# Dealing dependent beats of the dense work into different gaps between pick groups

## The edit

A beat and what it needs go to different gaps.

A function `needs(beat)` lists, for the stages mla, ret, ln, pool and finish, the beats of the same stage whose result a beat uses. When `deal` comes to a beat that needs a beat already in the gap, it closes the gap and puts the beat into the next one. The order of the beats is kept, and the loop over `level` is the same, so the level and the shares of VectorE are worked out anew from the new dealing. Stages such as in, out, q, score and topk have no entry in `needs`, and needs across stages are not looked at.

```diff
+def needs(beat):
+
+    stage, i = beat
+    kind, *a = stage
+    if kind in ("ret", "ln", "pool", "finish"):
+        return [(stage, i - 1)]
+    if kind != "mla":
+        return []
+    m = a[0]
+    nt, n = len(TILES[m]), 0
+    got = []
+    if nt <= i < 2 * nt:
+        got = [i - nt]
+    elif 2 * nt <= i < 4 * nt:
+        got = [i - 1] if i % 2 else [(i - 2 * nt) // 2 + nt, i - 1]
+    elif i < 4 * nt + 2 and i >= 4 * nt:
+        got = list(range(nt, 2 * nt))
+    elif i >= 4 * nt + 2:
+        got = [i - 1] + ([4 * nt, 4 * nt + 1] if (i - 4 * nt - 2) % 4 == 0 else [])
+    return [(stage, j) for j in got]
...
                 while left:
-                    p, v = left[0][0]
+                    (p, v), beat = left[0]
                     if gaps[i] and shares(pe + p, dve + v)[0] > level:
                         break
+                    if any(other in needs(beat) for other in gaps[i]):
+                        break
                     pe, dve = pe + p, dve + v
                     gaps[i].append(left.pop(0)[1])
```

## What the kernel has to compute

```python
def trunk_layer(x, mods, P, l, ctx):
    sh1, sc1, g1, sh2, sc2, g2 = mods
    h = rmsnorm(x, P['norm1'][l]) * (1 + sc1) + sh1
    mix, new = token_mix(h, P, l, ctx)      # mla, ret, conv, pool between two projections
    x = x + g1 * mix
    h = rmsnorm(x, P['norm2'][l]) * (1 + sc2) + sh2
    x = x + g2 * peer(h, P['peer_w_q'][l], P['peer_subkeys'][l], P['peer_u'][l], P['peer_v'][l])
    return x, new

def peer(...):
    ...
    def block(args):
        xb, eb, gb = args
        a = jnp.einsum('td,thkd->thk', xb, u_tab[eb])
        coef = gb.astype(xb.dtype) * jax.nn.gelu(a)
        return jnp.einsum('thk,thkd->td', coef, v_tab[eb])
```

## Baseline

| | before |
|---|---|
| time, median of 3 runs | 2517.97 us (2517.7 to 2520.21) |
| profiled execution, its own time | 2520.76 us |
| its span | 2519.0 us |
| busy PE / DVE / ACT / POOL | 1897.6 / 1690.5 / 558.3 / 1526.6 us |
| HBM read, mean rate | 936.55 MB, 373 GB/s |
| DMA share of the chain that ended last | 27% |

### One profiled run, no edit

How to read it: one execution, slowest core, us unless ns; L and a number is a source line. 1 busy time by engine, 2 the same in 40 slices (tenths; PEclk the granted TensorE clock), 3 DMA queues, 4 the chain that set the end, 5 groups by cost and what they waited for, 6 DMA issues and landing times.

```text
span 2519.0 us, 19520 instructions
## 1 busy us (share of the span) xinstructions
PE 1897.6 (75%) x5234; PEld 841.1 (33%) x5234; DVE 1690.5 (67%) x3772; ACT 558.3 (22%) x1378; POOL 1526.6 (61%) x1562
## 2 busy tenths in 40 slices
PE   7879888786777665696777778687677777777776
PEld 2434444442232222243332334345333223222222
DVE  0338786875999455567879667685978886554444
ACT  2422233221122002212322212422222111111111
POOL 2006565666777444666766755575677777677774
PEclk9879988898999767898888898898899999999999
DMA  9919988999999999999999999799999999999997
GB/s 339 364 45 389 404 333 291 358 382 405 409 409 409 399 373 362 360 378 406 373 406 406 379 395 407 274 368 342 374 409 409 409 409 409 396 410 409 409 410 303
DMA packets 299044, 939.90 MB, mean 373 GB/s; under 512 B 33765, under 2 KB 47433, under 8 KB 298937
## 3 DMA queue, kind: packets, MB, share of 16 engines
q0 software_dynamic: 222496, 809.28, 82.3%
q1 hardware_dynamic: 74376, 127.39, 13.8%
q10 hardware_dynamic: 2064, 2.00, 0.2%
HBM read 936.55 MB, written 2.00 MB: 373 GB/s over the span
## 4 chain that ended last, share of the span: by engine, by line
DVE 28%; DMA 27%; PE 19%; POOL 11%; issue 7%; ACT 4%; SPq 1%; DVEq 0%; ACTq 0%
DVE ubuf L2189 13%; DMA vbuf<-in_peer_v_dram,eidx 11%; PE ysum L1276 7%; DMA ubuf<-in_peer_u_dram,eidx 7%; POOL ubuf L2246 5%; POOL vbuf L2246 5%; DMA wring<-in_w_mod_dram 4%; DMA wring<-in_w_in_dram 3%; PE bank L976 3%; DVE acc L2182 3%; PE bank L1240 2%; PE bank L1199 1%; DVE scratch L2060 1%; ACT hT L1399 1%; DVE scratch L2062 1%
## 5 line engine op out<-in xcount | busy, mean ns | idle before, releaser
L1276 PE MATMUL ysum<-vbuf,diag 128*128 128x512 f32 x2364 | 1192.9, 642 | 336.8 <-DMA vbuf<-in_peer_v_dram,eidx 185.1
L2189 DVE CUSTOM_DVE_ANT_0 ubuf<-ubuf,h_bank 128x1024 f32<-128x1024 f32 x768 | 907.1, 1218 | 301.4 <-DMA ubuf<-in_peer_u_dram,eidx 285.1
L2246 POOL DMA_INDIRECT vbuf<-in_peer_v_dram,eidx x768 | 761.2, 991 | 513.1 <-PE ysum L1276 295.1
L2246 POOL DMA_INDIRECT ubuf<-in_peer_u_dram,eidx x768 | 752.1, 979 | 428.0 <-issue 197.6
L1276 PEld LDWEIGHTS ysum<-vbuf,diag 128*128 128x128 f32 x2364 | 445.4, 202 | 1037.6 <-issue 543.7
L1663 ACT ACTIVATE act_dot<-dot 128x4 f32<-128x4 f32 x192 | 39.4, 205 | 1160.3 <-DVE dot L2189 1158.2
L2182 DVE SCALAR_TENSOR_TENSOR acc<-vbuf,coef,acc 128x1024 f32<-128x1024 f32 x171 | 219.4, 1283 | 65.7 <-DMA vbuf<-in_peer_v_dram,eidx 54.9
L1674 ACT ACTIVATE diag<-ident,coef 128x128 f32<-128x128 f32 x591 | 201.6, 393 | 223.9 <-DVE coef L2194 169.0
L976 PE MATMUL bank<-wring,hT 128*128 128x512 f32 (+1 forms) x424 | 192.4, 605 | 31.1 <-DMA wring<-in_w_in_dram 21.6
L976 PEld LDWEIGHTS bank<-wring,hT 128*128 128x128 f32 x424 | 82.9, 199 | 135.0 <-issue 92.0
L915 PE MATMUL bank<-wring,cond 128*32 128x512 f32 x256 | 70.7, 788 | 43.0 <-DMA wring<-in_w_mod_dram 43.0
(11 more groups left out here) (295 smaller groups left out, 1306.8 us busy)
## 6 DMA issues: line engine op xcount, KB each, us to landing
wring<-in_w_mod_dram SPq DMA_DIRECT2D x68, 512.0 KB, 15.4
wring<-in_w_in_dram SPq DMA_DIRECT2D x40, 512.0 KB, 12.5
wring<-in_w_out_dram SPq DMA_DIRECT2D x30, 512.0 KB, 11.6
ubuf<-in_peer_u_dram,eidx POOLq DMA_INDIRECT x768, 10.2
vbuf<-in_peer_v_dram,eidx POOLq DMA_INDIRECT x768, 10.2
wring<-in_peer_w_q_dram SPq DMA_DIRECT2D x24, 512.0 KB, 11.2
ubuf<-in_w_mod_dram SPq DMA_DIRECT2D x16, 512.0 KB, 11.6
wring<-in_w_in_dram SPq DMA_DIRECT2D x28, 256.0 KB, 12.4
```

Of the source, the lines that this page charges most:

```text
L1276: mm = pe.matmul(ysum[:, b, :], diag[:, (n - 1) % DIAGS, :], vbuf[:, pick % V_SLOTS, 512 * b:512 * b + 512], start=first and r == rows[0], ...
L2189: dve.tensor_tensor_reduce(ubuf[:, n % U_SLOTS, :], ubuf[:, n % U_SLOTS, :], h2_bank[:, :, :].rearrange("p b n -> p (b n)"), 1.0, 0.0, ALU ...
L2246: pool.indirect_dma_start(buf[:, n % slots, :], None, rows, bass.IndirectOffsetOnAxis(eidx[:, t % 2, p:p + 1], 0))\
```

## Forecast, written ahead of the run

The row fetch bounds an undisturbed lookup at 409 GB/s; in two-tile mixers, engines waiting for each other starve it. 28 us gained less 6 us for packing gives 22 us: 2518 - 22 = 2496 us, range 2462 to 2524.

## Measured

The kernel needs nearly the same time, 0.46% less.

The change makes the kernel a little faster: 2508.07 us (median of 7 runs, 2503.72 to 2511.59) against 2518.58 us (7 runs, 2517.51 to 2526.62), a ratio of 0.9954 with a 95% interval of 0.994 to 0.9968, or 10.5 us. The profiled execution has a span of 2509.7 us against 2519.0 us.

What follows compares the result with a forecast made beforehand.

Steps and rivals of the forecast that it cites:

- waits taken away: Gain where the DMA is below its rate: six tenths of 46.9 us of TensorE waits, 28 us, comes off the end.
- closer packing: Mixers spread over more of the 29 gaps pack the rest closer; just ahead of the first two-tile mixers, 6 us cost.
- waits between beats of one gap starve the row fetch in the two-tile mixers: Two-tile mixers: engines wait for each other, slots come free late, the fetch falls from 409 to 301 and 272 GB/s.
- four TensorE waits: Before probabilities' transposes (15.8, 6.7 us), latents' (10.1 us) and a normalised tile's (14.3 us); 46.9 us in all.
- The way to the other side: Lookup 0's level rises, 20 to 30 us of work lands in full gaps, waits merely move: about 2530 us; slower 0.20.

## Review

### Why the prediction was right in sign and range, and wrong in both terms

Predicted were 2496 us (2462 to 2524), measured 2508.07 us. The sum was a gain of 28 us from waits taken away less 6 us for closer packing; the measured sum is a gain of 46 us less 36 us. That the time lies in the range is in part luck: the gain was 18 us larger than forecast and the price 30 us larger, and the two misses work against each other and leave 12 us.

**The main cause.** Taking producer and consumer apart, into more gaps, speeds up the two-tile mixers of lookups 0 and 3 by 21 and 24 us above what the rows of their groups take; the gaps that this uses up are missing to the work around them, in all three lookups that were dealt anew, and that costs 36 us. With the rule in lookups 0 and 3 alone the kernel took 2497.68 us (0.9914 of before), with the rule in lookup 2 alone 2536.66 us (1.0068).

**That waits between beats of one gap starve the row fetch in the two-tile mixers: right.** Their rate rose from 331 to 379 and from 344 to 399 GB/s, where the fetch runs at 409 undisturbed. With the rule in these two lookups alone the kernel took 2497.68 us. With the same two stretches of 13 gaps, but the dependent beats put back together and the spare gaps left empty, the stretches took 12.5 and 19.9 us longer and the kernel 2526.06 us. So the larger number of gaps alone gives only 7.4 and 2.5 of the 19.9 and 22.4 us that the rule won in these stretches; the rest came with the distance of producer and consumer and the smaller gaps that go with it. The Trainium skill, page "Perfetto Trace Analysis", section "Roofline", says that a kernel whose matrix and memory utilization are both low is bound by stalls and dependencies. The trace agrees in part: in lookup 0's mixers neither was low, with TensorE busy 94.41 of 123.2 us and the DMA at 331 GB/s, but neither was at its limit, and the change brought both up, to 114.46 of 143.0 us and 379 GB/s.

**The gain, forecast at six tenths of four TensorE waits (46.9 us), or 28 us: too small.** The stretches gained 45.7 us. The step that failed is the gauge. The four waits did not all go: those for the probabilities did (15.8 and 6.7 us), and the one for a normalised tile fell from 14.3 to 3.6 us, but it lies behind the mixers (at 1713 us) and not in them. Ahead of the transposes of the latents 8.3 of 10.1 us stayed in lookup 0, and another 6.2 us came in lookup 3. The latents are ready there in time; TensorE waits for a PSUM bank that VectorE's retention step, a beat of the same gap, has still to empty. The change looks only at results within one stage, not at banks, so it leaves such a pair together. In lookup 0's mixers TensorE waited 28.7 us in all before and 26.9 us after, or 3.2 and 2.1 us a group, while a group fell from 13.7 to 11.0 us. VectorE's waits inside a gap, of which the prediction counted none, were part of the matter: its wait for the attention scores, 16.7 us in lookup 3's mixers, is gone. The gauge that fits is the time of the stretch above what its rows take at 409 GB/s: 31.0 and 36.8 us in lookups 0 and 3, of which 9.8 and 13.2 us were left.

**The price of closer packing, forecast at 6 us and placed ahead of the first mixers: too small by six times, and mostly in the wrong place.** Ahead of the mixers it was 9.8 us, behind them 25.8 us, where output projection, queries and search lie. The search shows why. These are the windows of the same search beats of lookup 2 but one, before (8 gaps) and after (7 gaps; busy us on PE, PEld, DVE, ACT, POOL, granted clock, DMA share, GB/s):

```profile
1307.60:1401.00 93.40, 68.30 (x148) 27.80 (x146) 89.29 (x260) 18.60 (x49) 62.91 (x65) 0.91 1.00 391
```
```profile
1329.80:1420.20 90.40, 63.17 (x128) 27.00 (x128) 86.61 (x269) 17.10 (x43) 54.40 (x57) 0.84 0.92 331
```

VectorE is busy 96% of the time in both. Giving up a gap saves it 3.0 us there, since the beats and their time stay, but the gap itself, moved to the mixers, still has to fetch its rows, 10.25 us, and the DMA falls from 391 to 331 GB/s meanwhile. That is 7.2 of the 11.0 us that lookup 2 lost behind its mixers. The Trainium skill, page "Perfetto Trace Analysis", section "Identifying the Most-Contended Engine", takes the occupancy of VectorE as a fair measure of how near it is to its limit; 96% beside a fetch at 331 GB/s agrees. One joined gap was another possible cause: with the rule in lookup 2, queries, scores and search met in it, and VectorE waited 10.2 us for the scores. With that gap alone taken apart the wait fell to 2.4 us and the gap from 22.8 to 14.9 us, but the next seven gaps took 7.3 us more and the lookup 396.7 us as before. In those seven gaps VectorE was busy 91.80 of 97.70 us. So in the search VectorE's own work in the gaps that are left is the limit, not that wait.

**Lookup 2 was not in the sum at all.** The prediction spoke of the two-tile stages, but the rule acts on the one-tile mixers of lookup 2 too. Their fetch already ran at 385 of 409 GB/s; apart they take 10 gaps instead of 6 and win 0.9 us, and the rest of that lookup pays 15.7 us. With its mixers grouped as before and the rest packed as with the rule the kernel took 2540.85 us, no better than 2536.66 with the rule: the loss is the packing's, not the mixers'.

**The way to the other side (the schedule's level too high in lookup 0, waits merely moved, 2530 us): half of it came.** The level rose by 1.9 in lookup 0 and waits did move, but lookup 0 still gained 8.3 us; the lookup that became slower was lookup 2, by 14.7 us.

What stays open: lookup 0 varies by some 6 us between executions of the same dealing (411.8, 411.9, 413.3 and 418.3 us), so differences of that size between whole kernels were read from the stretches and not from the medians. How much of the cost of packing in lookups 0 and 3 is VectorE's and how much TensorE's was not tried. Nor was a dealing with as many small gaps whose cuts leave dependent beats together, so the distance itself and the smaller work per gap are not told apart.

### What to carry to other kernels

In work dealt into the gaps of a stream, a dependence inside one gap is paid for by the stream; look for it where the stream's rate falls and no engine is full, and size the gain by the stretch's time above the stream's own time, not by adding up one engine's waits. Then count the gaps that the separation uses up: they are taken from other work, and where that work already fills an engine (here VectorE at 96% in the search) giving up a gap saves only 3.0 of the 10.25 us that its rows take elsewhere. So apply such a rule only to the stages whose rate is low: with it in the two lookups whose mixers ran at 331 and 344 GB/s the kernel gained 21.4 us, with it also in the one whose mixers ran at 385 GB/s it gained 10.5 us. And look beyond results: a buffer or bank that one beat frees and another takes is a dependence too, and here it held 8.3 and 6.2 us that the rule did not see.

### What the runs showed that I had not expected

A gap without other work behind a stall takes 5.1 us, half the 10.25 us that its rows need at 409 GB/s: the rows already lie in the buffers and VectorE's four dots (1.22 us each) set the pace. With the dependent beats of the two-tile mixers put back together in 13 gaps, all four empty gaps of lookup 0 took 5.1 us and VectorE waited for no rows in that stretch, and yet the stretch was 12.5 us longer than with the beats apart: the buffers make good a part of a stall, not all of it.
